# Other PSUM banks for the fifth Hyena projection, an earlier last residue sum, and the skip weight on ScalarE

## The diff under test

The fifth projection goes to banks 0, 6 and 7, in the order 0, 7, 6; the first projection of a round fills its banks in the order 1, 2, 0 and waits for the fifth's release only before bank 0. The fifth's SiLU becomes two instructions. The filter tiles take their banks in another order, with the wait for the last SiLU before the third tile. The residue sums of the last spectrum stand ahead of the second sums of the tokens' second frequency tile on VectorE. ScalarE multiplies v by the skip weight before it is spilled, and so spills it later in the round; VectorE's multiplication after the load goes. The two state stores count on the output semaphore.

```diff
+FILTER_BANK = (2, 4, 0, 2, 4, 2, 0, 2, 4)
...
+        def hyena_bank(j, n):
+
+            return (0, 6, 7)[n] if j == 4 else 3 * (j % 2) + n
...
-                    if j < 2:
-                        pe.wait_ge(d_rel[4 - j], c + 1)
-                    else:
-                        pe.wait_ge(d_rel[j - 2], c + 1)
-                    for n in range(3):
-                        last = product3(bank[:, 3 * (j % 2) + n, 0:T3], [([m[j % 3][:, k, :] for m in (w_hi, w_lo)],
+                    if j:
+                        pe.wait_ge(d_rel[3 if j == 1 else j - 2], c + 1)
+                    for n in ((1, 2, 0) if j == 0 else (0, 2, 1) if j == 4 else range(3)):
+                        if j == n == 0:
+                            pe.wait_ge(d_rel[4], c + 1)
+                        if j == 4 and n == 1:
+                            pe.wait_ge(v_rel6, c * 2 + 3)
+                        last = product3(bank[:, hyena_bank(j, n), 0:T3], [([m[j % 3][:, k, :] for m in (w_hi, w_lo)],
...
-            pe.wait_ge(d_rel[4], CA + 1)
             pe.wait_ge(d_rel[3], CA + 1)
...
             for t in range(NT):
+                if t == 2:
+                    pe.wait_ge(d_rel[4], CA + 1)
                 if t >= 3:
-                    pe.wait_ge(sd_made, t - 2)
+                    pe.wait_ge(sd_made, max(u for u in range(t) if filter_bank(u) == filter_bank(t)) + 1)
                 for j in range(2):
-                    last = nc.tensor.matmul(bank[:, 2 * (t % 3) + j, :], z_two[t], fw3[:, j * DA:(j + 1) * DA], start=True, stop=True)
+                    last = nc.tensor.matmul(bank[:, filter_bank(t) + j, :], z_two[t], fw3[:, j * DA:(j + 1) * DA], start=True, stop=True)
...
-                spill(c, v_ready, 1, vt, "sp_v", sp_v)
                 w_split_hi(4, c, 1)
                 act.wait_ge(d_mm, c * 5 + 4)
                 nc.scalar.activation(split(ga, 3), bank[:, 3:6, 0:T3], ACT.Silu).then_inc(d_rel[3], 1)
                 act.wait_ge(v_T6, c * 2 + 2)
                 nc.scalar.copy(vtm[:, PROMPT, bass.ds(c * P, P)], bank[:, 6, 0:P]).then_inc(v_rel6, 1)
+                nc.scalar.activation(vt, vt, ACT.Identity, scale=col[:, bass.ds(c + R_SKIP, 1)]).then_inc(v_skip, 1)
+                spill(c, v_skip, 1, vt, "sp_v", sp_v)
...
-                nc.scalar.activation(split(gb, 3), bank[:, 0:3, 0:T3], ACT.Silu).then_inc(d_rel[4], 1)
+                nc.scalar.activation(gb[:, 0:T3], bank[:, 0, 0:T3], ACT.Silu)
+                nc.scalar.activation(split(gb[:, T3:TOK], 2), bank[:, 6:8, 0:T3], ACT.Silu).then_inc(d_rel[4], 1)
...
             dve.wait_ge(z_made, 1)
-            spectrum_of_v()
             for p in range(4):
                 residue_sum(3, p, sum_k)
+            link(spectrum_of_v())
             residues_summed(3)
             products(1, lambda p: None)
...
-                link(tscal(vf, vf, col[:, R_SKIP + c:R_SKIP + c + 1], None, ALU.mult))
```

More of the change, by code:

```diff
@@ L275, in build @@
         kr_rot, kr_T, kr_cp = sem("kr_rot"), sem("kr_T"), sem("kr_cp")
-        st_state = sem("st_state")
         wr_in, d_mm, d_mid, d_rel = sems("wr_in", 5), sem("d_mm"), sem("d_mid"), sems("d_rel", 5)
@@ L308, in build @@
         out_ready, st_out = sem("out_ready"), sem("st_out")
+        v_skip = sem("v_skip")
         dve_done, pool_done = sem("dve_done"), sem("pool_done")
@@ L339, in input_bank, with filter_bank @@
             return 4 + e % 3 if e < 8 else 4 + e % 2
+        def hyena_bank(j, n):
+            return (0, 6, 7)[n] if j == 4 else 3 * (j % 2) + n
+        def filter_bank(t):
+            return FILTER_BANK[t]
         def ds1(x):
@@ L410, in _ @@
             sp.wait_ge(l_lat, NT)
-            sp.dma_start(T["state_ckv"], lat[PROMPT % 2][:, RANK:]).then_inc(st_state, 16)
-            sp.dma_start(T["state_krope"], kro[:, 9, :]).then_inc(st_state, 16)
+            sp.dma_start(T["state_ckv"], lat[PROMPT % 2][:, RANK:]).then_inc(st_out, 16)
+            sp.dma_start(T["state_krope"], kro[:, 9, :]).then_inc(st_out, 16)
             def w_load(j, ahead, used, c):
@@ L428, in _ @@
             sp.wait_ge(l_T, NT + 1)
-            sp.wait_ge(st_state, 32)
+            sp.wait_ge(st_out, 32)
             sp.dma_start(wm_row, T["w_mod2"][0, 0]).then_inc(wm_in[0], 16)
@@ L562, in _ @@
                 sp.dma_start(T["y_prompt"][:, a], xo[:, PROMPT, a]).then_inc(st_out, 16)
-            sp.wait_ge(st_out, 16 * (NT + 1))
-            sp.wait_ge(st_state, 32)
+            sp.wait_ge(st_out, 32 + 16 * (NT + 1))
         @block.tensor
@@ L1716, in _ @@
                 dve.wait_ge(fh_mm, t + 1)
-                b = 2 * (t % 3)
+                b = filter_bank(t)
                 tt_(sd[:, t, :, :], bank[:, b:b + 2, :], decay[t].unsqueeze(1).broadcast_to([P, 2, DA]), ALU.mult).then_inc(sd_made, 1)
```

## The computation

```python
u = short_conv(u, conv_w, conv_b)
x0, x1, v = jnp.split(u, 3, axis=-1)
v = v * x1
h_fwd, h_bwd = hyena_filters(L, *filt)
kern = jnp.concatenate([h_fwd, jnp.zeros((1, D_A), jnp.float32), h_bwd[:0:-1]], axis=0)
vf = jnp.fft.rfft(v.astype(jnp.float32), n=2 * L, axis=1)
kf = jnp.fft.rfft(kern, n=2 * L, axis=0)
y = jnp.fft.irfft(vf * kf[None], n=2 * L, axis=1)[:, :L]
y = y.astype(u.dtype) + v * skip
return y * x0
...
y = jnp.concatenate([y_a * jax.nn.silu(g_a), o_b * jax.nn.silu(g_b)], axis=-1) @ w_out
```

## The kernel as it stood

| what | value |
|---|---|
| time, median of 3 runs | 1349.06 us (1346.74 to 1350.37) |
| the profiled execution's own time / its span | 1347.92 us / 1345.9 us |
| PE busy | 1274.8 us (95%) |
| DVE busy | 771.5 us (57%) |
| ACT busy | 406.8 us (30%) |
| POOL busy | 217.0 us (16%) |
| projection loop, last three rounds | 200.0 to 395.5 us of the span |
| filters, spectra, products, inverses | 395.5 to 557.4 us |

### Profiler output for the unedited kernel

One profiled execution on the slowest core, in us unless ns is written; L12 is line 12 of the kernel. 1 busy time (PEld: TensorE's weight loads), 2 busy tenths in 40 slices (PEclk: granted clock), 3 DMA queues, 4 the chain that ended last, 5 costly groups with the idle time before them and its releaser, 6 DMA issues.

```text
span 1345.9 us, 16948 instructions
## 1 busy us (share of the span) xinstructions
PE 1274.8 (95%) x6376; PEld 1011.9 (75%) x6376; DVE 771.5 (57%) x1126; ACT 406.8 (30%) x711; POOL 217.0 (16%) x163
## 2 busy tenths in 40 slices
PE   5988999999998989899999999999999999999997
PEld 2787999999983446665555555578899999999886
DVE  5532565565655497877787788854433333334643
ACT  2533211111123112344443444545441111112321
POOL 1011200000004200035445455500000000000000
PEclk9999999999999999899999999999999999999999
DMA  8321234434342120600000000032121101013511
GB/s 364 128 87 52 78 119 138 143 113 162 109 150 94 32 90 12 212 14 6 1 29 0 24 0 18 16 116 94 64 92 34 33 33 33 33 33 109 204 47 63
DMA packets 32607, 107.00 MB, mean 80 GB/s; under 512 B 3979, under 2 KB 8271, under 8 KB 31152
## 3 DMA queue, kind: packets, MB, share of 16 engines
q1 hardware_dynamic: 30832, 99.30, 20.8%
q10 hardware_dynamic: 1728, 7.08, 1.4%
HBM read 89.66 MB, written 16.66 MB: 79 GB/s over the span
## 4 chain that ended last, share of the span: by engine, by line
PE 55%; DVE 9%; issue 3%; ACT 1%; DMA 1%; DVEq 0%; SPq 0%; POOLq 0%; POOL 0%; ACTq 0%
PE bank L572 21%; PE bank L1022 14%; PE bank L891 6%; PE bank L916 4%; PE bank L784 2%; DVE amax_part L1859 2%; PE bank L872 2%; PE bank L1094 1%; PE bank L850 1%; DVE amax_part L1861 1%; PE bank L927 1%; DMA WR<-w_io_in 1%; DVE SCR L1892 1%; PE bank L1104 1%; PE bank L801 1%
## 5 line engine op out<-in xcount | busy, mean ns | idle before, releaser
L572 PE MATMUL bank<-H_r,WR_r 128*128 128x384 f32 x1728 | 352.1, 336 | 2.2 <-DVE H_r L2037 1.2
L572 PEld LDWEIGHTS bank<-H_r,WR_r 128*128 128x128 f32 x1728 | 303.0, 188 | 4.0 <-DVE H_r L2037 1.5
L572 PE MATMUL bank<-H_r,SCR_r 128*128 128x384 f32 x480 | 161.1, 336 | 0.0
L2193 POOL TENSOR_TENSOR fw<-fw,SCR 128x1024 f32<-128x1024 f32 x54 | 131.3, 2431 | 65.5 <-ACT SCR L1452 64.7
L1452 ACT ACTIVATE SCR<-bank 128x512 f32<-128x512 f32 x144 | 83.4, 598 | 107.1 <-PE bank L891 79.5
L572 PE MATMUL bank<-H_r,WX_r 128*128 128x384 f32 x384 | 99.6, 340 | 6.9 <-ACT SCR L1345 3.7
L2119 POOL TENSOR_SCALAR ssq<-ssq 128x1 f32<-128x1 f32 (+1 forms) x31 | 7.1, 228 | 560.9 <-ACT bank L1153 454.4
L572 PEld LDWEIGHTS bank<-H_r,SCR_r 128*128 128x128 f32 x480 | 90.6, 189 | 0.0
L1022 PE MATMUL bank<-KV_r 128*128 128x512 f32 x256 | 80.9, 392 | 0.0
L916 PE MATMUL bank<-SCR 128*64 128x512 f32 x288 | 78.7, 616 | 0.0
L572 PEld LDWEIGHTS bank<-H_r,WX_r 128*128 128x128 f32 x384 | 70.0, 191 | 8.4 <-ACT SCR L1345 4.6
(11 more groups left out here) (329 smaller groups left out, 2184.5 us busy)
## 6 DMA issues: line engine op xcount, KB each, us to landing
LATS<-w_mod_in SPq DMA_DIRECT2D x32, 512.0 KB, 3.4
SCR<-w_in_in SPq DMA_DIRECT2D x20, 512.0 KB, 3.6
SCR<-x_sample_in SPq DMA_DIRECT2D x16, 512.0 KB, 7.7
H<-w_mod_in SPq DMA_DIRECT2D x4, 2048.0 KB, 22.1
WR<-w_io_in SPq DMA_DIRECT2D x16, 512.0 KB, 3.5
sp_rows<-SCR SPq DMA_DIRECT2D x9, 512.0 KB, 2.6
KV<-sp_rows SPq DMA_DIRECT2D x9, 512.0 KB, 9.2
H<-w_oe_in SPq DMA_DIRECT2D x2, 2048.0 KB, 12.5
```

Source lines behind the costliest of these rows:

```text
L572: last = nc.tensor.matmul(out, l, r, start=(n == 0), stop=(n == len(pairs) - 1))
L2193: ptt(p_acc, pT[0] if kt == 1 else p_acc, pT[kt % 3], ALU.add).then_inc(p_added, 1)
```

## Expected

The prediction took TensorE to bound the kernel where the change acts, except in waits for PSUM banks or VectorE. 3.7 + 3.1 = 6.8 us, less 0.8, gave 1349.06 - 6.0 = 1343.1 us, range 1340.0 to 1347.8.

## Timing with the edit

Faster: a run takes 0.71% less time than it did.

The changed kernel took 1340.0 us (median of 4 runs, 1338.85 to 1340.13) beside 1349.05 us before (4 runs, 1346.74 to 1350.37): a ratio of 0.9929, 95% interval 0.9909 to 0.9949. In 30 later runs the kernel before had a median of 1348.0 us, so the gain is 8 to 9 us. The two profiled executions took 1347.92 and 1340.08 us, with spans of 1345.9 and 1338.3 us, so the traces have 7.6 us of the difference to show.

A forecast was written before the change was run, and what follows sets the result against it.

The forecast's parts named there:

- The turns, taken as 3.7 us: Projection loop: TensorE's wait for the last SiLU before the next round's first product, 3.7 us over three turns, goes.
- 0.8 us taken off for the loop's own turn and the later spill of the tokens: Loop turn hidden by the wait, and token spill leaving ScalarE about 15 us later beside modulation loads: 0.8 us deducted.
- Nothing counted for the filters, since VectorE waits there for the decay load: Before the filter matmuls: the 1.2 us wait goes, but nothing counted, as VectorE's filter products then wait for the decay load.
- The residue sums, 4 us won and 0.9 lost to a later product set: Spectra: TensorE starts near 497, not 500.93; VectorE's second product set ends later, near 530.2; of 4 us, 3.1 stay.
- The strongest way to slower, the spill delaying the loads behind it: Later spill delays modulation loads, hence each round's weight split and the final decay load, about 3 us each: 1352 us.

The follow-up runs named there:

- with only a filler behind it: Changed kernel plus nine matmuls of 128 columns, values unused, while TensorE waits for the second product set: 1336.99 us, ratio 0.9909.
- With one of them filled: Kernel before plus fourteen matmuls of 128 columns, values unused, while TensorE waits for GpSimd's magnitudes ahead of the second column sum: 1347.14 us, ratio 0.9994.

## Looking back

### Why the prediction's mechanisms held and its sum came out too small

The prediction was 1343.1 us with a range from 1340.0 to 1347.8; the kernel took 1340.0 us, at the range's very edge (by the ratio of 0.9929 it would be 1339.5). The gain was 9.05 us by the medians and 7.6 us by the traced spans, against 6.0 forecast.

Main cause: TensorE no longer waits for the last SiLU at the three turns of the projection loop. Three rounds took 190.6 us in the changed kernel and 190.6 us with this part alone, against 195.1 us before. The second cause is the earlier residue sum, worth about 3.2 us where TensorE takes up the inverse transforms behind the second product set. TensorE's clock then takes some 1.4 to 1.9 us at each place where it falls.

The steps that failed are terms of the sum. It was 3.7 us for the turns, 0.8 taken off, nothing for the filters and 3.1 for the residue sums: 6.0. The traces have 4.5 for the turns, nothing taken off, 2.1 up to the spectra behind the filters, and 3.2 for the residue sums, of which 1.8 were lost again to the clock.

- **The turns, taken as 3.7 us.** Right in kind, too small. They were worth 4.5 us. The view of waits counts 1.2 us a turn, from the recorded end of the last matmul, which overlaps the next one's start. From start to start the turn took 1.56 us before (200.06 to 201.62) and 0.17 us after (199.87 to 200.04), and the next two matmuls took 0.45 us there (201.62 to 202.07), against 0.35 after: 1.5 us a turn. The spacing of the starts, not the recorded wait, shows what a turn costs.
- **0.8 us taken off for the loop's own turn and the later spill of the tokens.** This step failed: neither costs anything. The first matmul of the next round follows the last at the usual spacing of 0.17 us. With the skip weight and its later spill alone, the time from the loop's first SiLU to the first attention projection was 360.3 us, exactly as before (1347.42 us for the kernel beside 1348.00).
- **Nothing counted for the filters, since VectorE waits there for the decay load** (the tables that the filter tiles are multiplied by)**.** This step failed, in its sum and in its reason. The time from the last SiLU to the restart of the spectra shrank by 2.1 us. Some 1.65 us of that are the clock: four matmuls behind the second column sum (TensorE's sum over the filter magnitudes) took 1.98 us instead of 3.38, and the sum's own two 1.02 instead of 1.27. The other 0.45 us came with the filters' banks: the second column sum came 28.6 us after the last SiLU, against 29.1 before and 29.1 with the old banks put back into the changed kernel. Over all traces it came 28.85 to 29.09 us after in the six kernels with the old banks, and 28.63 and 27.58 us after in the two with the new ones. The decay load was not what held it with the old banks: with the skip weight alone VectorE's third filter product did not wait for it and came 7.5 us after the last SiLU instead of 8.8, and the column sum still came 29.0 us after it. The 1.65 us are not the banks' doing. With the old banks put back the four matmuls took 1.99 us too, and the clock fell at the next idle, at 433 us, instead; that kernel took 1341.4 us, and from the loop's first SiLU to the attention it was 0.4 us longer. In this profile of the changed kernel neither place had a fall; in another execution of the same code up to there, with only a filler behind it, both had one. So these 1.65 us are luck.
- **The residue sums, 4 us won and 0.9 lost to a later product set.** Right to a tenth up to the inverse: between the restart of the spectra and the inverse behind the second product set the changed trace is 3.2 us shorter, against 3.1 forecast. What failed is the step from there to the end. The new wait of 1.93 us for the second product set was counted by its length alone, and the clock fell behind it: sixteen matmuls took 5.41 us instead of 3.62. Of 3.2 us, 1.4 reached the attention. With the residue order alone the same happened, and the kernel gained 1.7 us up to the attention. With the old filter banks put back into the changed kernel the same wait had no fall behind it (3.72 us), so this loss, too, comes in some executions and not in others.
- **The strongest way to slower, the spill delaying the loads behind it.** It didn't happen: the skip weight alone moved nothing.

Summed over the traces: 0.2 ahead of the loop, 4.5 in its three rounds, 2.1 to the spectra, 3.2 to the inverses, less 1.8 behind the new wait, is 8.2, and the first attention projection came 8.2 us earlier; 0.6 of that was lost up to the end of the span. The loop, the residue order and the skip weight, each alone, saved 3.9, 1.7 and 0.0 us from the loop's first SiLU to the attention, 5.6 of the 8.0 of the whole. The profiles of those parts had two clock falls there each, that of the whole one; that agrees with most of the missing 2.4 us, but no run holds the clock fixed, so this share is argued and not shown. The 1.4 us between the medians' gain and the traces' lie within the scatter of the runs.

### What to carry to other kernels

Look for the bank whose release is waited for at the turn of a loop, and let the next round begin on banks that are already free: here it paid 1.5 us a turn, more than the 1.2 of the view of waits, because the cost is read from one matmul's start to the next one's start. When an order is changed so that one wait shrinks and another appears, price the matmuls behind the new wait too, at both clock levels. A part that only lightens an engine off the path, as the skip weight did here, is worth nothing by itself.

### What was not expected of the hardware

TensorE's clock fell behind idle times of 1.88, 1.93, 2.05, 3.35 and 5.18 us, and in other executions it did not fall behind 1.88, 1.93, 2.05 and 3.33 us, at the same matmuls of the program. With one of them filled (3.35 us, in the kernel before) the fall came 14 us later, at the next idle, and the time from the loop's first SiLU to the attention stayed 360.3 us; in two kernels without a filler it came there too, so no run shows that a filler holds the clock. Such a fall cost 1.4 to 1.9 us (48 matmuls of the first inverse took 11.97 and 12.54 us instead of 10.60), and the granted clock of the stretches of 3 to 4 us behind the idle was 0.52 to 0.64. The Trainium skill, page "TensorE: Matmul & The Clock Gate", Part 1, says that the throttled state, at half the rate, is the default and that activity releases it; the traces agree in the level (0.55 of full speed from 500.9 to 504 us before) and in the recovery under steady matmuls (1.00 from 504 us).

The work ahead of the loop, where the change touches only the semaphore of the state stores, also scattered: the loop's first SiLU started between 197.7 and 202.8 us in the eight traces. The clock goes with it: the kernel with the loop's part alone, which started last, and the one with the filters' part undone, which started among the first, by stretch:

```profile
30.00:60.00 30.00, 27.31 (x209) 23.60 (x209) 17.83 (x21) 14.83 (x24) 2.02 (x4) 0.89 0.52 196
60.00:100.00 40.00, 34.71 (x253) 33.86 (x252) 14.77 (x37) 18.70 (x47) 4.43 (x10) 0.91 0.20 73
```

```profile
30.00:60.00 30.00, 26.66 (x224) 22.73 (x224) 17.94 (x21) 15.55 (x26) 2.03 (x4) 1.00 0.53 195
60.00:100.00 40.00, 34.69 (x268) 33.85 (x267) 15.75 (x40) 19.09 (x52) 5.32 (x12) 0.96 0.20 73
```

At a granted clock of 0.89 and 0.91 fewer matmuls fit into these 70 us (462 against 492). So a median of four runs can be off by a microsecond or two, as much as a part is worth here, and marks within one trace tell more of a part.
